# A root mean square norm between a mixer and a convolutional feed-forward stage: the row factor moved from the rows to the up projection's result

### What does this kernel compute?

```python
def rmsnorm(x, g):
    xf = x.astype(jnp.float32)
    y = xf * lax.rsqrt(jnp.mean(xf * xf, axis=-1, keepdims=True) + EPS)
    return (y * g.astype(jnp.float32)).astype(x.dtype)

def conv_ffn(xn, w_up, conv_w, conv_b, w_down):
    h = xn @ w_up                                   # 1024 -> 2 * 2816
    C = h.shape[-1]
    h = lax.conv_general_dilated(h, conv_w[:, None, :].astype(h.dtype), window_strides=(1,),
                                 padding=[(CONV_WIDTH - 1, 0)],      # three taps along the tokens
                                 dimension_numbers=('NWC', 'WIO', 'NWC'),
                                 feature_group_count=C) + conv_b
    a, b = jnp.split(h, 2, axis=-1)
    return (jax.nn.silu(a) * b) @ w_down

...
        h = h + hybrid_mixer(rmsnorm(h, norm_mix_g[l]), ...)
        h = h + conv_ffn(rmsnorm(h, norm_ffn_g[l]), w_up[l], conv_w[l], conv_b[l], w_down[l])
    return rmsnorm(h, norm_final_g)
```

### What was edited?

The rows are turned without their factor, straight out of `res`, as soon as the sums are there. The factors of all 256 tokens are brought onto all partitions: VectorE multiplies the identity by each token tile's roots, TensorE multiplies a square of ones by these two diagonals after the first up chunk, and ScalarE copies the result to SBUF (`rstd`). In every block VectorE multiplies the up projection in PSUM (128 x 512) by `rstd` into a new SBUF buffer `unit`. ScalarE's first tap and VectorE's two taps read `unit` in place of PSUM, and the PSUM bank is free after the multiplication. The four scalings of `res` (three on ScalarE, one on VectorE) go away.

```diff
--- before.py
+++ after.py
@@ -297,6 +297,9 @@
         ar = Arena("conv")
         cv = [ar(f"cv{i}", [P, 2, S]) for i in range(2)]
         sig = [ar(f"sig{i}", [P, S]) for i in range(2)]
+        unit = [ar(f"unit{i}", [P, 2, S]) for i in range(2)]
+
+        root_diag, root_ps = dev[:, 0, :].rearrange("p (t n) -> p t n", t=ST), ps[:, 4, 0:S]
         hid_hi.append([ar(f"hi{i}", [P, 1, S], F32R) for i in range(2)])
         hid_lo.append([ar(f"lo{i}", [P, 1, S], F32R) for i in range(2)])
 
@@ -345,6 +348,9 @@
             sem(n) for n in ("scored", "a_masked", "ket_out", "u_done", "state0", "states", "o_done", "o_squared",
                              "sig_in", "gated"))
         hid_hi_in, hid_lo_in, conv_in, conv_sig = sem("hid_hi_in"), sem("hid_lo_in"), sem("conv_in"), sem("conv_sig")
+        root_turned, root_of_all, diag_in = (
+            sem(n) for n in ("root_turned", "root_of_all", "diag_in"))
+        unit_read = sem("unit_read")
         conv_tap, conv_prod, x_added = sem("conv_tap"), sem("conv_prod"), sem("x_added")
 
         bias_masked, qk_half = sem("bias_masked"), sem("qk_half")
@@ -392,6 +398,8 @@
 
         def rows_normed(at, t, n):
 
+            if at == 4:
+                return x_added, 4 + 2 * t + n + 1
             if t == 1 and n == 0:
                 return normed, at + 1
             return act_normed, 3 * at + (3 if t else n + 1)
@@ -527,7 +535,8 @@
                 for n in range(2):
                     e.wait_ge(*rows_normed(at, t, n))
                     for k in range(4 * n, 4 * n + 4):
-                        last = e.matmul(turned_tile(at, t, k), dev_rows[:, t, k * P:(k + 1) * P], ident[:, :],
+                        rows = res if at == 4 else dev_rows
+                        last = e.matmul(turned_tile(at, t, k), rows[:, t, k * P:(k + 1) * P], ident[:, :],
                                         is_transpose=True, start=True, stop=True, skip_group_check=True)
                     last.then_inc(x_turned, 1)
 
@@ -769,6 +778,12 @@
                     row_chunk(down_chunk(m, i), at + 1, hid_hi[m][p], hid_lo[m][p], 0, tiles, i == 0)
 
                 chunk_by_k(up_chunk(m, 0), up_use(m, 0), x_ready(at))
+                if m == 2:
+                    e.wait_ge(diag_in, 2)
+                    for t in range(ST):
+                        last = e.matmul(root_ps[:, t * P:(t + 1) * P], ones_sq[:, :], root_diag[:, t, :], start=True, stop=True,
+                                        skip_group_check=True)
+                    last.then_inc(root_turned, 1)
                 project(up_chunk(m, 1), up_use(m, 1))
                 for i in range(2, n_blocks - 1):
                     if m < 2 and i == 9:
@@ -1392,25 +1407,23 @@
 
             for i in range(3):
                 split_hi(J_OUT2 + 2 + i)
-            for n in range(2):
-                row_squares(4, 0, n)
-            row_squares(4, 1, 0)
-            for n in range(2):
-                scale_rows(4, 0, n)
-            row_squares(4, 1, 1)
-            scale_rows(4, 1, 1)
+            for t in range(ST):
+                for n in range(2):
+                    row_squares(4, t, n)
             input_hi(4)
             split_hi(HELD[4])
+            e.wait_ge(root_turned, 1)
+            e.activation(rstd[:, :], root_ps, ACT.Copy).then_inc(root_of_all, 1)
 
 
             def conv(i, mid=None):
-                w, p = W[f"cv{i}"], i % 2
-                e.wait_ge(chunk_done, up_chunk(2, i) + 1)
+                p = i % 2
+                e.wait_ge(*evacuated(W[f"cv{i}"]))
                 if i >= 2:
                     e.wait_ge(hid_lo_in, 32 + i - 1)
                 for x in range(2):
                     col = FT2 * x + i
-                    e.activation(cv[p][:, x, :], halves(w)[:, x, :], ACT.Identity, bias=v_of("conv_b", col),
+                    e.activation(cv[p][:, x, :], unit[p][:, x, :], ACT.Identity, bias=v_of("conv_b", col),
                                  scale=v_of("conv_w", 2 * 2 * FT2 + col)).then_inc(conv_in, 1)
                 if mid is not None:
                     split_hi(mid)
@@ -2175,20 +2188,28 @@
             square_root(4, 0)
             add_part(4, 1, 1)
             square_root(4, 1)
-            rms_second(4)
             input_lo(4)
+            for t in range(ST):
+                e.wait_ge(row_pow, ROOT_AT[4] + t + 1)
+                e.tensor_scalar(root_diag[:, t, :], ident[:, :], row_root[:, t, 3:4], None, ALU.mult).then_inc(diag_in, 1)
             split_lo(HELD[4])
 
 
             def conv(i, half_lo=None, whole_lo=None):
                 w, p = W[f"cv{i}"], i % 2
-                b = halves(w)
+                b = unit[p]
 
                 def tap(n, x):
                     return v_of("conv_w", 2 * FT2 * n + FT2 * x + i)
 
                 if half_lo is not None:
                     split_lo(half_lo, 0, 2)
+                e.wait_ge(chunk_done, up_chunk(2, i) + 1)
+                e.wait_ge(root_of_all, 1)
+                if i >= 2:
+                    e.wait_ge(conv_in, 2 * i - 2)
+                    e.wait_ge(unit_read, i - 1)
+                e.tensor_tensor(b[:, :, :], halves(w), rstd[:, :].unsqueeze(1).broadcast_to([P, 2, S]), ALU.mult).then_inc(bank_free[w % 2], 1)
                 e.wait_ge(conv_in, 2 * i + 2)
                 steps = [own.of(e.scalar_tensor_tensor(
                     out=cv[p][:, x, 1:S], in0=b[:, x, 0:S - 1], scalar=tap(1, x), in1=cv[p][:, x, 1:S], op0=ALU.mult,
@@ -2198,13 +2219,13 @@
                                        in1=cv[p][:, 0, 2:S], op0=ALU.mult, op1=ALU.add).then_inc(conv_tap, 1)
                 e.wait_ge(dve_step, steps[1])
                 e.scalar_tensor_tensor(out=cv[p][:, 1, 2:S], in0=b[:, 1, 0:S - 2], scalar=tap(0, 1),
-                                       in1=cv[p][:, 1, 2:S], op0=ALU.mult, op1=ALU.add).then_inc(bank_free[w % 2], 1)
+                                       in1=cv[p][:, 1, 2:S], op0=ALU.mult, op1=ALU.add).then_inc(unit_read, 1)
                 if half_lo is not None:
                     split_lo(half_lo, 1, 2)
                 e.wait_ge(conv_sig, i + 1)
                 n = own.of(e.tensor_tensor(cv[p][:, 0, :], cv[p][:, 0, :], sig[p][:, :], ALU.mult))
                 e.wait_ge(dve_step, n)
-                e.wait_ge(*evacuated(w))
+                e.wait_ge(unit_read, i + 1)
                 e.tensor_tensor(cv[p][:, 0, :], cv[p][:, 0, :], cv[p][:, 1, :], ALU.mult).then_inc(conv_prod, 1)
                 e.wait_ge(hid_hi_in, 32 + i + 1)
                 e.tensor_tensor(hid_lo[2][p][:, 0, :], cv[p][:, 0, :], hid_hi[2][p][:, 0, :].bitcast(F32),
```

### What did one profiled run look like?

One profiled execution on the slowest core, in us unless ns is written; L12 is line 12 of the kernel. 1 busy time (PEld: TensorE's weight loads), 2 busy tenths in 40 slices (PEclk: granted clock), 3 DMA queues, 4 the chain that ended last, 5 costly groups with the idle time before them and its releaser, 6 DMA issues. The chain is left out here.

```text
span 1094.6 us, 16545 instructions
## 1 busy us (share of the span) xinstructions
PE 1042.9 (95%) x6776; PEld 934.5 (85%) x6776; DVE 804.7 (74%) x1105; ACT 506.4 (46%) x681; POOL 67.8 (6%) x143
## 2 busy tenths in 40 slices
PE   7999989999999999999999998999899989999995
PEld 7987779898898898879898997788798879999995
DVE  3498888989887867568776557668774858777775
ACT  2474434343432766534433334533346455555553
POOL 2001210000000121000000000100000000000000
PEclk9999998999999899999999999899899999999998
DMA  9969766899886474325955453543333435555551
GB/s 342 378 230 325 270 231 246 304 339 339 322 319 226 157 257 145 120 112 180 378 186 193 165 193 131 176 146 125 116 116 116 162 123 173 182 198 184 176 190 59
DMA packets 35051, 227.94 MB, mean 208 GB/s; under 512 B 4096, under 2 KB 4224, under 8 KB 10144
## 3 DMA queue, kind: packets, MB, share of 16 engines
q1 hardware_dynamic: 25232, 167.01, 43.4%
q0 software_dynamic: 9744, 59.87, 14.6%
HBM read 225.82 MB, written 1.05 MB: 207 GB/s over the span
## 5 line engine op out<-in xcount | busy, mean ns | idle before, releaser
L1445 DVE TENSOR_TENSOR weight_lo<-weight_raw,weight_hi 128x2048 fp32r<-128x2048 f32 (+1 forms) x188 | 361.6, 1926 | 106.1 <-ACT weight_hi L1027 105.8
L421 PE MATMUL ps<-act_hi,weight_hi 128*128 128x256 f32 x1336 | 337.0, 290 | 2.7 <-DVE act_lo L1570 2.7
L1027 ACT ACTIVATE weight_hi<-weight_raw 128x2048 fp32r<-128x2048 f32 (+2 forms) x168 | 299.4, 1786 | 78.9 <-PE ps L421 76.7
L421 PE MATMUL ps<-act_lo,weight_hi 128*128 128x256 f32 x1336 | 332.4, 286 | 0.0
L421 PEld LDWEIGHTS ps<-act_hi,weight_hi 128*128 128x128 f32 x1336 | 259.8, 194 | 12.8 <-issue 10.5
L421 PEld LDWEIGHTS ps<-act_lo,weight_hi 128*128 128x128 f32 x1336 | 260.3, 195 | 3.2 <-issue 1.0
L421 PE MATMUL ps<-act_hi,weight_lo 128*128 128x256 f32 x1336 | 182.4, 283 | 0.0
L421 PEld LDWEIGHTS ps<-act_hi,weight_lo 128*128 128x128 f32 x1336 | 169.2, 191 | 0.4
L421 PE MATMUL ps<-weight_hi,mlp_hi 128*128 128x512 f32 x256 | 101.8, 398 | 0.0
L421 PE MATMUL ps<-weight_hi,mlp_lo 128*128 128x512 f32 x256 | 100.9, 394 | 0.0
L1209 ACT ACTIVATE mlp_hi<-mlp_relu 128x512 fp32r<-128x512 f32 x32 | 20.3, 633 | 156.1 <-DVE mlp_relu L1870 148.8
(11 more groups left out here) (319 smaller groups left out, 1345.9 us busy)
## 6 DMA issues: line engine op xcount, KB each, us to landing
weight_raw<-weights SPq DMA_DIRECT2D x144, 1024.0 KB, 5.0
ada_raw<-ada POOLq DMA_DIRECT2D x48, 1024.0 KB, 6.5
weight_raw<-weights SPq DMA_DIRECT2D x23, 512.0 KB, 3.6
row_g<-ln_rows POOLq DMA_DIRECT2D x4, 512.0 KB, 4.3
row_b<-ln_rows POOLq DMA_DIRECT2D x4, 512.0 KB, 6.6
att_bias<-rel_bias POOLq DMA_DIRECT2D x16, 128.0 KB, 3.1
square<-ada_rows POOLq DMA_DIRECT2D x3, 512.0 KB, 3.9
dev<-x_in SPq DMA_DIRECT2D x1, 1024.0 KB, 5.7
```

Of the source, the lines that this page charges most:

```text
L421: return e.matmul(o, a, b, start=start, stop=False, skip_group_check=True)
L1027: e.activation(weight_hi[h][:, 0:size], weight_raw[r][:, 0:size], ACT.Copy).then_inc(hi_full[h], 1)
L1445: ins = e.tensor_tensor(weight_lo[h][:, c], weight_raw[r][:, c], weight_hi[h][:, c].bitcast(F32), ALU.subtract)
```

### How fast was the old version?

| what | before |
|---|---|
| median of three runs | 1099.0 us (1097.58 to 1099.05) |
| profiled execution, its own time | 1096.28 us |
| its span in the profile | 1094.6 us |
| TensorE (PE) busy, whole span | 1042.9 us, 95% |
| VectorE (DVE) busy | 804.7 us, 74% |
| ScalarE (ACT) busy | 506.4 us, 46% |
| PE, DVE, ACT busy in 880 to 900 us (norm, turning) | 16.89, 11.75, 11.01 of 20 us |
| PE, DVE, ACT busy in 980 to 1020 us (blocks) | 40.00, 29.42, 22.32 of 40 us |
| PE, DVE, ACT busy in 1060 to 1080 us (last blocks) | 18.71, 15.02, 10.11 of 20 us |

### Faster or slower?

The edit cost 0.68% of the run time.

| what | before | after |
|---|---|---|
| median | 1098.29 us (4 runs) | 1105.67 us (4 runs, 1104.62 to 1106.87) |
| ratio to before, 95% interval | | 1.0068 [1.0051, 1.0086] |
| profiled execution, its own time | 1096.28 us | 1104.62 us |
| span in the profile | 1094.6 us | 1102.9 us |
| PE, DVE, ACT busy, whole span | 1042.9, 804.7, 506.4 us | 1044.4, 818.0, 506.3 us |

The change made the kernel slower by 0.68%. The forecast was 1099.3 us with a range up to 1103.0. TensorE's busy time grew by 1.5 us, VectorE's by 13.3 us, ScalarE's not at all.

A forecast was written before the change was run, and what follows sets the result against it. In the blocks TensorE has no idle time, 8.52 us each, with VectorE's loop about even. The terms -1.9 - 0.8 + 0.55 + 0.5 + 0.5 + 1.4 gave about +0.3 us: 1099.3 us, between 1096.5 and 1103.0.

The forecast's parts named there:

- calling VectorE's loop even with TensorE's: In the blocks: VectorE's loop becomes about 8.5 to 8.9 us, about even with TensorE's 8.52 us per block.
- 0.5 us for the first blocks: First blocks, which have little lead: TensorE may stall there by 0.5 us.
- 0.5 us for the loop: In the blocks: VectorE's loop, about even with TensorE's, may add 0.5 us.
- ScalarE's two first taps would take 0.8 us out of SBUF: In every block: ScalarE's two first taps take perhaps 0.8 us out of SBUF, against 1.02 us out of PSUM.
- VectorE's taps would gain 0.2 us: In every block: VectorE's loop is some 0.2 us shorter if the taps out of SBUF are faster.
- The strongest way to slower: Blocks: loop of 8.8 us exceeds TensorE's 8.52 by 0.28 over some 20 blocks, about 5 us, 1104 us; slower had chance 0.3.
- The end: Last block: multiplication and ScalarE's taps come on top before VectorE's last taps, 0.69 + 0.8 less 0.1, 1.4 us.
- the norm: At the norm: root and scaling leave the chain, 1.9 us earlier, perhaps 0.8 us from the clock, 0.55 us of matmuls added.
- the shorter chain: At the norm: turning follows the last sum and VectorE is free at 890.1 instead of 892.03, 1.9 us earlier.
- the clock: Behind the norm: with less idle on TensorE the stretch of reduced clock may shrink, an estimated 0.8 us.
- the matmuls with the ones: On TensorE: two added float32 matmuls at 0.28 us cost 0.55 us.

### Why was the prediction wrong?

The change turns a normed stage's rows without their factor, straight from the sums, and multiplies every up projection (22 blocks of 128 x 512) by the factors out of PSUM, ahead of a three-tap convolution. The forecast was no change that counts, 1099.3 us; the kernel went from 1098.3 to 1105.7 us.

**The main cause.** The multiplication put VectorE's chain in every block above TensorE's time for a block: 8.87 us against 8.52. VectorE's loop was 7.1 us of its own chain and 1.43 us of waiting for ScalarE's first taps, which waited for TensorE. With the change it is 0.68 us of multiplication, 1.16 us in which VectorE waits for ScalarE's two first taps, which now read the product, and 7.03 us of the rest: 8.87 us (922.55 to 931.42 us in the trace), and TensorE waits about a third of a microsecond in nearly every block for the weight remainders that VectorE makes in between. What shows it: with half of a weight remainder moved between the multiplication and the taps, so that VectorE works while ScalarE does, all work kept, a block takes 8.52 us again, the stretch of the blocks is 6.9 us shorter, and the kernel lost 0.20% to before instead of 0.68%, which is 5.3 us less of 1098. With the multiplication kept but nothing reading its product (the feed-forward stage then works on rows without their factor), the kernel took 1.0002 of before. So it is not the 15 us of added VectorE work but the wait that it created on a chain with little slack.

**The step that failed: calling VectorE's loop even with TensorE's, and pricing it at 0.5 us.** The prediction gave the loop 8.5 to 8.9 us, less some 0.2 if the taps got faster, called that about even with TensorE's 8.52, and counted 0.5 us for the first blocks and 0.5 us for the loop. The measured 8.87 us lies within its 8.5 to 8.9; what it cost was 6.9 us. Two guesses, for which the prediction named no row, pulled it down: that ScalarE's two first taps would take 0.8 us out of SBUF instead of 1.02 out of PSUM, and that VectorE's taps would gain 0.2 us. The instructions of the convolution by tile (duration ns min/median/max), before and after, show neither:

```profile
L1413 ACT ACTIVATE conv_cv<-ps,vec x44: 548/558/566, 901.0 to 1076.0; 128x256 f32<-128x256 f32 x44
L2193 DVE SCALAR_TENSOR_TENSOR conv_cv<-ps,vec,conv_cv x44: 472/477/483, 902.1 to 1077.3; 128x255 f32<-128x255 f32 x44
```

```profile
L1426 ACT ACTIVATE conv_cv<-conv_unit,vec x44: 585/594/603, 896.5 to 1082.9; 128x256 f32<-128x256 f32 x44
L2214 DVE SCALAR_TENSOR_TENSOR conv_cv<-conv_unit,vec,conv_cv x44: 475/481/486, 897.7 to 1083.9; 128x255 f32<-128x255 f32 x44
```

Out of SBUF ScalarE's tap is 36 ns slower and VectorE's tap no faster. The Trainium skill, in "VectorE: DVE Perf Modes", section "The TRN2 errata — SBUF-src ops pay a fixed extra latency per instruction", has a table of cycles by which ScalarE needs 52 cycles at 1.2 GHz more for a source in SBUF than in PSUM, by estimate 43 ns, and VectorE 62 cycles at 0.96 GHz less, by estimate 65 ns. The 36 ns of this trace are near the first; the second does not show here (481 ns against 477), in an instruction of which only one of two inputs moved from PSUM to SBUF. With the measured 1.16 us of waiting the loop is 0.35 us above TensorE's, and that is paid in nearly every block. The stretch from the first up chunk to the last grew by 8.86 us, where 0.55 + 0.5 + 0.5 were forecast: 0.45 us remain with the norm's part alone, 1.5 us more with the multiplication and the moved remainder, where TensorE still stalls in the first blocks, and the other 6.9 us are the loop. The strongest way to slower that the prediction named, a loop of 8.8 us that loses 0.28 us in each of some 20 blocks, 5 us and 1104 us in all, is the mechanism that happened, at a somewhat higher price; but the stated range ended at 1103.0, below that time.

**The end: mis-sized too, 5.6 us instead of 1.4.** Three things add up. The multiplication and ScalarE's taps in front of the last block's taps cost 1.87 us, seen with the moved remainder, where VectorE was ahead of TensorE again and TensorE's wait for the last product rose only from 1.74 to 3.61 us. With the change VectorE had no lead left and came later by 2.1 us more, and the wait was 5.70 us. Behind it TensorE's clock was at its lower level, and of its last eighteen matmuls the first twelve took 4.74 us instead of 3.06. TensorE's first matmul behind that wait, and the stretch behind it (length, PE, PEld, DVE, ACT, POOL busy, granted clock, DMA share, GB/s):

```profile
1087.09 0.79 PE L429 MATMUL ps<-weight_hi,conv_hi 128*128 128x512 f32 x1 [5.70 <-DVE conv_lo L2231]
```

```profile
1087.09:1089.09 2.00, 2.00 (x5) 1.61 (x6) 0.31 (x1) 0.00 (x0) 0.00 (x0) 0.50 0.00 0
```

The prediction counted the first with 1.4 us and neither of the others. The kernel with the moved remainder pays at the end too, 26.71 us instead of 22.16, which is more than its whole loss of 2.2 us.

**What was right: the norm.** The forecast was 1.9 us from the shorter chain, 0.8 us from the clock (a guess, worked out from no row) and 0.55 us given back to the matmuls with the ones. The chain gave 2.09 us: from the last sum's end to the first up matmul it was 4.35 us before and 2.26 us after. With the clock it gave 1.17 us more: the first two passes of the first up chunk took 5.44 us at a granted clock of 0.54 for most of them before, and 4.27 us at 1.00 after. The rows are stretches of TensorE's first up chunk, before and after (columns as above):

```profile
893.48:897.20 3.72, 3.72 (x18) 3.71 (x19) 3.22 (x9) 3.72 (x10) 0.04 (x1) 0.54 0.02 4
```

```profile
888.48:892.70 4.22, 4.12 (x32) 3.92 (x33) 3.59 (x11) 4.22 (x9) 0.60 (x1) 1.00 0.02 4
```

With the norm's part alone and no multiplication in the blocks the kernel took 0.9978 of before, 2.4 us (0.4 to 4.4) faster; with the matmuls with the ones the stretch of the blocks was 0.45 us longer. How much of the gain is the clock's rests on one trace of before.

**What stays open.** Counted from the last sum, the traces of before and after differ by 11.2 us, while the runs differ by 7.5 us (5.6 to 9.5). The identical part ahead of the sum differed by 2.9 us between the two profiled executions: near 785 us TensorE waited 2.81 us at one place before the change, with a granted clock of 0.81 between 773 and 800 us, and 1.28 us at the same place after it, at 1.00. In the traces of the three other kernels that wait was short too (0.83 to 1.31 us). The trace of the norm's part alone is 5.6 us shorter than that of before, but its runs are faster by only 2.4 us (0.4 to 4.4), so the short wait is hardly a lasting gain. Which share of the 11.2 us a mean execution sees was not measured.

### What carries over to other kernels?

Where one engine is full and a second one has a serial chain close behind it, add a new step with its waits to the chain's length per round and compare that with the full engine's round; a busy share of 74% did not show it here, and an excess of 0.35 us is paid in every round once the lead is spent. Where an engine makes a product that another engine must read before the first can go on, look for work of its own to put into that wait: the same instructions in another order were worth 5.3 us here. And a wait at the end of a kernel can cost more than itself: with 0.6 us more of it the end took 2.15 us longer, because TensorE's clock fell.

### What did the runs show of the hardware that was not expected?

At the end of the kernel a wait of 1.74 us left TensorE's clock at its full level, and one of 2.34 us was followed by the lower one. After 1.74 us without matmuls the last eighteen ran at the full 2.4 GHz (before the change, and with the norm's part alone). After 2.34 us (multiplication kept, its product unread) the clock stood at 0.66 of full in the next 2 us, at 0.50, its lower level, in the 2 us behind them and at 0.99 after that. From TensorE's first matmul behind the wait to the start of the last sum it took 4.48 us without the lower clock, 6.05 us after 2.34 us of idle time, 7.22 us after 3.61 us (moved remainder) and 6.16 us after 5.70 us (the change): the longest wait did not cost the most. The 0.6 us between the first two waits so came with an end 2.15 us longer. The Trainium skill, in "TensorE: Matmul & The Clock Gate", section "What's actually happening", says that throttled is the default state and activity releases it; the drop after an idle stretch and the return during the last matmuls agree with that.
